# A product-key expert layer: the first 36 blocks of U as plain fp32 matmuls, the low parts of U from block 36 on GpSimd, the row products spread from there

## The chip, the core and the metric

One NeuronCore of a Trainium2 chip runs the whole step. Its engines are TensorE (PE; PEld is its weight load), VectorE (DVE), ScalarE (ACT), GpSimd (POOL) and SyncE (SP, here a DMA queue only). The metric is the device time of one execution in microseconds (us), as the median of several runs. All tensors are float32 in HBM.

## The reference, cut to what the change touches

Two trunk layers over 384 tokens: 128 prompt tokens and 256 sample tokens, 1024 wide. Each layer is an attention mixer and then a PEER expert retrieval, which is where everything below happens. There are 128 x 128 = 16384 experts per layer; each token picks 16 of them in each of 8 heads.

```python
def peer_ffn(h, w_q, sub_k1, sub_k2, u_tab, v_tab):
    q = (xt @ w_q).reshape(n_tok, PEER_HEADS, PEER_DKEY)
    s1 = jnp.einsum('thd,nd->thn', q[..., :half], sub_k1)
    s2 = jnp.einsum('thd,nd->thn', q[..., half:], sub_k2)
    v1, i1 = lax.top_k(s1, PEER_TOPK)
    v2, i2 = lax.top_k(s2, PEER_TOPK)
    ...
    top_s, pos = lax.top_k(cand_s, PEER_TOPK)
    idx = jnp.take_along_axis(cand_i, pos, axis=-1)
    g = jax.nn.softmax(top_s, axis=-1)
    def chunk(args):
        u = jnp.take(u_tab, ic, axis=0)
        act = jax.nn.gelu(jnp.einsum('chkd,cd->chk', u, xc), approximate=False)
        return jnp.einsum('chk,chkd->cd', gc * act, jnp.take(v_tab, ic, axis=0))
```

## The kernel before, in words

The engines run five programs written out by hand, which meet only at semaphores. Per layer the expert part has these stages.

**Queries and picks.** `retrieve` on PE (L839) streams 16 blocks of `w_q`, DVE's `retrieve` (L1589) finds the top 16 of each half (`top16`), forms the 256 sums per head (L1630), takes their top 16 (`winners`), and turns positions into expert numbers (`pairs`, L1641 to L1659) and softmax gates (`gates`). It does this first for the prompt's tokens, which ends with the semaphore `p_rows` (L1677), and then for the sample's, which ends with `picked` (L1681).

**The sample's 256 tokens are computed densely.** U and V are cut into 128 blocks of 128 experts, 512 KB each. `hidden(b)` (PE, L890) multiplies block b of U with all 256 tokens, `gelu(b)` (ACT, L1124) evicts the result. `build(p)` (PE, L873) makes the gate matrix from one-hot rows that DVE writes (`one_hots`, L1691) and that need `picked`; `part(p)` (ACT, L1134) evicts it. `product(b)` (DVE, L1711) multiplies gate and activation, and `outer(b)` (PE, L896) multiplies the result with block b of V in plain fp32 and accumulates in PSUM. PSUM has no room for everything, so the order is:

- Stage A, blocks 0 to PLAIN - 1 = 47: `hidden` alone; the activations go to HBM (`gelu_half`). Then `picks` (L860) waits for `picked`.
- Stage B, blocks 48 to 63: `hidden(b)` and two `build` of 32 matmuls in all.
- Stage O, `outer(0)` to `outer(63)`; from the 32nd on each with one `build`. The activations are fetched back from HBM.
- Stage C, blocks 64 to 127: `hidden(b + 1)`, a `build` in the first half of them, `outer(b)`.

`hidden` uses a split: ACT rounds the loaded block to an fp32r high part (`high`, L1017), POOL or DVE subtracts to get the low part (`low`, L499 and L1721), and `parts` (L626, three matmuls at L628 to L630) multiplies high by high, high by low and low by high. So a block is 8 x 3 matmuls of 256 columns. Blocks go through a ring of RING = 4 slots (raw, high and low). The set `raw` (L282) lists the chunks that are not split; until now those are V's. SP's `load` (L401) refills a slot when its low part is made (`lo_done`), or, for a chunk in `raw`, when PE has used it (`used`).

The low parts in stages A and B: POOL makes those of blocks 4 to 51 in `experts` (L540), after `ahead` made 0 to 3; DVE makes 52 to 63 between its one-hots, and all of the second half.

**The prompt's 128 tokens are computed by gathers.** For pick r, POOL's `gather(l, r)` (L531) fetches with one indirect DMA the U row (r < 128) or V row of that pick for each of the 128 tokens, 512 KB, into one of ROWS = 6 row buffers; a gather waits until the buffer's last user is done (`row_used`). DVE's `dot(k)` (L1730) multiplies and sums a U row with the token's features HP; after 128 of them ACT takes the gelu (`p_dots`, L1185), DVE multiplies with the gates (`weigh`), and `accumulate(k)` (L1741) adds the V rows. DVE does one dot in each of the 16 blocks of stage B, 3 in every 2 blocks of stage O, the last 16 in the first 8 blocks of stage C, and all accumulations from block 73 to the end.

The features that all this reads: `features` (DVE L1339, ACT L1037, POOL L514) writes the layer's input in fp32 to HF, rounds it to `x_hi` and subtracts to `x_lo`. HF lies at the start of the arena, where `retrieve` puts its scores soon after.

## Time and profile before

| | us |
|---|---|
| median of 3 runs | 2933.95 (2921.36 to 2942.88) |
| the profiled execution | 2944.07 |
| its span, first to last instruction | 2942.2 |
| PE busy in the span | 2668.6 (91%) |
| DVE busy | 1974.5 (67%) |
| POOL busy | 1425.9 (48%) |

The profiled execution is 1.87 us longer than its span and 10 us above the median. A busy PE is one with a matmul in its pipeline; the granted clock says at which of its two levels (0.5 is 1.2 GHz, 1.0 is 2.4 GHz) it ran. A plain fp32 matmul stands in the trace as two records. "L903" is line 903 of the kernel; a bracket at the end of a timeline row is the idle time before it and what ended it.

### The profile page before, as it was taken

The page shows a single profiled execution, that of the slowest core. Times are in us where ns is not written, and L with a number is a line of the kernel's source. Part 1 is how long each engine was busy: PE and PEld are TensorE (multiplying, and loading weights), DVE is VectorE, ACT ScalarE, POOL GpSimd, SP SyncE. Part 2 cuts the span into 40 slices and gives each one's busy share as a digit, 9 for nine tenths or more (in the row PEclk, how much of TensorE's full clock was granted, in tenths as well). Part 3 has the DMA queues.
Part 4 walks back from the last instruction along what each step waited for, and adds up shares of the span by engine and source line. Part 5 has one row for each costly group of instructions (what it writes and reads, how often), then busy time and mean ns, then how long its engine had stood idle before and what let it go on. Part 6 is the DMA issues. An engine that isn't in the chain of part 4 may idle for free.

```text
span 2942.2 us, 38986 instructions
## 1 busy us (share of the span) xinstructions
PE 2668.6 (91%) x14882; PEld 1975.3 (67%) x14882; DVE 1974.5 (67%) x3947; ACT 851.6 (29%) x1471; POOL 1425.9 (48%) x840
## 2 busy tenths in 40 slices
PE   6788769988999999999969996999799999999995
PEld 2655559978845577766647665998784456677663
DVE  2446446998657767767663445599875776677666
ACT  2356534442200022222234633354220001222222
POOL 3647545991254434445545803499214443344552
PEclk9899889998999999999979967999899999999998
DMA  6475423774599978889944802377459997788994
GB/s 239 120 162 157 150 65 111 214 240 143 186 395 370 325 276 289 298 316 371 351 147 116 230 8 67 102 203 241 147 161 380 383 322 278 267 312 295 372 359 162
DMA packets 223699, 686.36 MB, mean 233 GB/s; under 512 B 32827, under 2 KB 65995, under 8 KB 223002
## 3 DMA queue, kind: packets, MB, share of 16 engines
q1 hardware_dynamic: 145216, 398.52, 41.2%
q0 software_dynamic: 77728, 284.98, 27.6%
q8 instruction: 120, 1.97, 0.3%
q14 instruction: 65, 0.53, 0.1%
q10 hardware_dynamic: 570, 0.36, 0.0%
HBM read 663.97 MB, written 23.69 MB: 234 GB/s over the span
## 4 chain that ended last, share of the span: by engine, by line
PE 67%; DVE 18%; DMA 9%; POOL 2%; issue 2%; ACT 2%; SPq 0%; ACTq 0%; DVEq 0%; POOLq 0%
PE ps L903 26%; PE ps L886 8%; PE ps L628 8%; PE ps L629 8%; PE ps L630 8%; DMA ring<-in_u 5%; POOL ring_lo L502 2%; DMA ring<-in_v 2%; PE ps L772 2%; DVE arena L1656 2%; PE ps L791 2%; DVE arena L1652 2%; DMA ring<-in_w_mod 1%; DVE ss L1637 1%; DVE arena L1658 1%
## 5 line engine op out<-in xcount | busy, mean ns | idle before, releaser
L903 PE MATMUL ps<-ring,arena 128*128 128x512 f32 x2048 | 934.6, 603 | 13.8 <-DVE arena L1719 10.4
L502 POOL TENSOR_TENSOR ring_lo<-ring,ring_hi 128x1024 fp32r<-128x1024 f32 x268 | 698.1, 2625 | 359.9 <-ACT ring_hi L1021 359.2
L628 PE MATMUL ps<-x_hi,ring_hi 128*128 128x256 f32 (+1 forms) x2304 | 723.9, 314 | 17.0 <-POOL ring_lo L502 8.2
L629 PE MATMUL ps<-x_lo,ring_hi 128*128 128x256 f32 (+1 forms) x2304 | 668.1, 290 | 0.0
L903 PEld LDWEIGHTS ps<-ring,arena 128*128 128x128 f32 x2048 | 380.4, 193 | 427.6 <-issue 407.9
L630 PE MATMUL ps<-x_hi,ring_lo 128*128 128x256 f32 (+1 forms) x2304 | 667.3, 290 | 0.0
L1021 ACT ACTIVATE ring_hi<-ring 128x1024 fp32r<-128x1024 f32 x420 | 442.4, 1057 | 683.7 <-DMA ring<-in_u 546.6
L537 POOL DMA_INDIRECT arena<-in_u_rows,arena x256 | 301.4, 1177 | 562.5 <-DVE arena L1733 530.6
L537 POOL DMA_INDIRECT arena<-in_v,arena x256 | 367.4, 1435 | 421.2 <-DVE arena L1747 327.3
L628 PEld LDWEIGHTS ps<-x_hi,ring_hi 128*128 128x128 f32 x2304 | 444.0, 193 | 54.7 <-issue 38.0
L629 PEld LDWEIGHTS ps<-x_lo,ring_hi 128*128 128x128 f32 x2304 | 444.0, 193 | 28.2 <-issue 28.2
L630 PEld LDWEIGHTS ps<-x_hi,ring_lo 128*128 128x128 f32 x2304 | 443.0, 192 | 0.0
L1724 DVE TENSOR_TENSOR ring_lo<-ring,ring_hi 128x1024 fp32r<-128x1024 f32 x152 | 186.0, 1224 | 262.1 <-ACT ring_hi L1021 257.8
L1747 DVE SCALAR_TENSOR_TENSOR arena<-arena 128x1024 f32<-128x1024 f32 x254 | 325.6, 1282 | 16.2 <-DVE arena L1747 0.9
L1733 DVE CUSTOM_DVE_ANT_0 arena<-arena 128x1024 f32<-128x1024 f32 x256 | 305.9, 1218 | 0.0
L886 PEld LDWEIGHTS ps<-arena 128*128 128x128 f16 x3072 | 264.6, 157 | 45.6 <-issue 41.8
L886 PE MATMUL ps<-arena 128*128 128x32 f16 (+1 forms) x3072 | 281.9, 262 | 6.9 <-ACT arena L1143 6.9
L1143 ACT ACTIVATE arena<-ps 128x256 f32<-128x256 f32 (+1 forms) x192 | 86.4, 450 | 562.5 <-PE ps L886 533.7
L1719 DVE SCALAR_TENSOR_TENSOR arena<-arena 128x256 f32<-128x256 f32 x256 | 107.8, 422 | 163.1 <-DMA arena<-gelu_half 142.6
L1132 ACT ACTIVATE arena<-ps 128x256 f32<-128x256 f32 x256 | 97.9, 382 | 375.3 <-PE ps L630 371.5
L1706 DVE TENSOR_TENSOR arena<-arena 128x1024 f16<-128x1024 f16 x192 | 133.5, 696 | 32.9 <-PE ps L886 29.0
L628 PE MATMUL ps<-ring_hi,x_hi 128*128 128x512 f32 (+2 forms) x312 | 123.1, 395 | 15.4 <-DVE x_lo L1353 11.9
(210 smaller groups left out, 2648.6 us busy)
## 6 DMA issues: line engine op xcount, KB each, us to landing
ring<-in_u SPq DMA_DIRECT2D x256, 512.0 KB
ring<-in_v SPq DMA_DIRECT2D x256, 512.0 KB
ring<-in_w_mod SPq DMA_DIRECT2D x96, 512.0 KB
ring<-in_w_in SPq DMA_DIRECT2D x36, 512.0 KB
ring<-in_w_q SPq DMA_DIRECT2D x32, 512.0 KB
gelu_half<-arena SPq DMA_DIRECT2D x128, 128.0 KB
arena<-gelu_half SPq DMA_DIRECT2D x128, 128.0 KB
ring<-in_w_out SPq DMA_DIRECT2D x16, 512.0 KB
```

The source lines that it names most:

```text
L502: pool.tensor_tensor(slot_lo[pos], slot[pos], f32(slot_hi[pos]), ALU.subtract).then_inc(lo_done(pos), 1)
L537: pool.indirect_dma_start(row[r % ROWS], None, table, bass.IndirectOffsetOnAxis(where[:, k:k + 1], axis=0)).then_inc(sem(f"row_in{r % ROWS ...
L628: mm(out, x[0], y[0], start=first, stop=False, skip_group_check=check)
L629: mm(out, x[0], y[1], start=False, stop=False, skip_group_check=check)
L630: return mm(out, x[1], y[0], start=False, stop=last, skip_group_check=check)
L886: ins = mm(ps[:, bank, width * t:width * t + width], OA[:, p % 2, :, t], ob[:, j, :, t], start=(j == 0), stop=(j == 1))
L903: ins = mm(ps[:, t + 3 * q, :], GL[:, b % GLS, P * t - P:P * t], slot[c % RING][:, 512 * q:512 * q + 512], start=(b == 0), stop=(b == KEYS ...
L1021: fn(slot_hi[pos], slot[pos], ACT.Copy).then_inc(hi_done(pos), 1)
L1706: tt(OA[:, p % 2], it(0, KEYS), IOT[:, :, :], ALU.is_equal)
L1724: tt(slot_lo[pos], slot[pos], f32(slot_hi[pos]), ALU.subtract).then_inc(lo_done(pos), 1)
L1733: dve.tensor_tensor_reduce(row[k % ROWS], row[k % ROWS], HP, 1.0, 0.0, ALU.mult, ALU.add, HSEL[:, k:k + 1]).then_inc(sem("row_used"), 1)
L1747: stt(HP, x, WSEL[:, k:k + 1], HP, ALU.mult, ALU.add).then_inc(sem("row_used"), 1)
```

## The change

PLAIN is 36. Blocks 0 to 35 of U are added to `raw`; `hidden` multiplies them as plain fp32 with the unrounded features, in 8 matmuls that stand as 16 records. HF has a second place for the expert part, over the row buffers 3 to 5 (`HFS[1]`), and stays there until block 35 is multiplied. ACT makes no high part and nobody a low part for these blocks. POOL makes the low parts of blocks 36 to 63; DVE makes none before block 64. Stage B is now blocks 36 to 63: blocks 36 to 51 with two builds each, 52 to 63 with none.

POOL's order in `experts` is now: wait for `p_rows`, three gathers, low parts 36 to 39, wait until block 35 is used, three gathers, then each low part 40 to 63 followed by one gather (two from block 56 on), then the other gathers. DVE does one dot per block in 36 to 51 and two in 52 to 63 (40 in stage B), the other 88 evenly over stage O, so that `p_dots` is signalled before stage C; `weigh` and the accumulations begin at block 65, 128 over 62 blocks in place of 54. ACT's exponentials move from blocks 18 and 38 to 12 and 29, the prompt's gelu from block 72 to 64, the norm's rows from before gather 208 to before gather 216.

```diff
-PLAIN = SPILL - PAIRS // 2
+PLAIN = 36
+HF_ROW = 3
-POOL_LOWS = 52
-        HF = ar(0, KC * TOK).rearrange("p (k t) -> p k t", k=KC)
+        HFS = [ar(at, KC * TOK).rearrange("p (k t) -> p k t", k=KC) for at in (0, Q_ROWS + HF_ROW * D)]
-            raw.update(range(c0 + SPILL, c0 + 2 * SPILL), range(c0 + 130, c0 + 256, 2), (c0 + 255,))
+            raw.update(range(c0, c0 + PLAIN), range(c0 + SPILL, c0 + 2 * SPILL), range(c0 + 130, c0 + 256, 2), (c0 + 255,))
...
             def experts(l):
                 c0 = start["uv", l]
-                for b in range(RING, 31):
+                pool.wait_ge(sem("p_rows"), l + 1)
+                for r in range(HF_ROW):
+                    gather(l, r)
+                for b in range(PLAIN, PLAIN + RING):
                     low(c0 + b)
-                pool.wait_ge(sem("p_rows"), l + 1)
-                for b in range(31, POOL_LOWS):
-                    if b - 31 < ROWS:
-                        gather(l, b - 31)
+                pool.wait_ge(used((c0 + PLAIN - 1) % RING), turn_of(c0 + PLAIN - 1))
+                for r in range(HF_ROW, ROWS):
+                    gather(l, r)
+                r = ROWS
+                for b in range(PLAIN + RING, SPILL):
                     low(c0 + b)
-                for r in range(ROWS, 2 * P):
-                    if r == 208:
+                    for _ in range(2 if 2 * (b - RING - PLAIN) >= PAIRS else 1):
+                        gather(l, r)
+                        r += 1
+                for r in range(r, 2 * P):
+                    if r == 216:
...
-                    columns_of(u_chunk(l, b), ps[:, bank, 0:STOK], P)
+                    if b >= PLAIN:
+                        columns_of(u_chunk(l, b), ps[:, bank, 0:STOK], P)
+                        return
+                    c = u_chunk(l, b)
+                    wait_loaded(pe, c)
+                    for k in range(KC):
+                        ins = mm(ps[:, bank, 0:STOK], slot[c % RING][:, P * k:P * k + P], HFS[1][:, k, P:],
+                                 start=(k == 0), stop=(k == KC - 1))
+                    ins.then_inc(used(c % RING), 1)
...
                 for b in range(PLAIN, SPILL):
                     hidden(b, 6 + b % 2)
-                    build(2 * (b - PLAIN))
-                    build(2 * (b - PLAIN) + 1)
+                    if 2 * (b - PLAIN) < PAIRS:
+                        build(2 * (b - PLAIN))
+                        build(2 * (b - PLAIN) + 1)
...
-                    if b + RING < SPILL:
+                    if PLAIN <= b + RING < SPILL:
                         high(u_chunk(l, b + RING))
-                    if b == 18:
+                    if b == 12:
                         exponents(0, 0, P)
-                    if b == 38:
+                    if b == 29:
                         exponents(1, P, STOK)
...
                 for b in range(PLAIN, SPILL):
-                    one_hots(2 * (b - PLAIN))
-                    one_hots(2 * (b - PLAIN) + 1)
-                    if b + RING < SPILL:
-                        low(u_chunk(l, b + RING))
-                    dot(dots)
-                    dots += 1
+                    more = 2 * (b - PLAIN) < PAIRS
+                    if more:
+                        one_hots(2 * (b - PLAIN))
+                        one_hots(2 * (b - PLAIN) + 1)
+                    for _ in range(1 if more else 2):
+                        dot(dots)
+                        dots += 1
+                early = dots
...
-                    for _ in range(2 - b % 2):
+                    while dots < early + (P - early) * (b + 1) // SPILL:
                         dot(dots)
                         dots += 1
+                dve.wait_ge(sem("row_used"), at["row_used"] + P)
+                dve.tensor_copy(ss[:, 25:26], HSEL[:, P - 1:P]).then_inc(sem("p_dots"), 1)
...
-                    if b == SPILL + 9:
+                    if b == SPILL + 1:
                         weigh()
-                    while b >= SPILL + 9 and sums < P and 54 * sums < P * (b - SPILL - 8):
+                    while b >= SPILL + 1 and sums < P and 62 * sums < P * (b - SPILL):
                         accumulate(sums)
                         sums += 1
```

## Rows read from the trace of the kernel before

**Rows 1.** The page: the chain that ended last, by engine.

```profile
PE 67%; DVE 18%; DMA 9%; POOL 2%; issue 2%; ACT 2%; SPq 0%; ACTq 0%; DVEq 0%; POOLq 0%
```

**Rows 2.** Stretches A, wait, B, O, C, layer 1's C: length, PE, PEld, DVE, ACT, POOL, clock.

```profile
506.30:654.80 148.50, 140.78 (x1155) 138.81 (x1153) 147.05 (x340) 73.23 (x105) 137.34 (x53) 1.00 0.74 222
654.80:679.20 24.40, 6.14 (x31) 6.14 (x30) 21.91 (x19) 2.59 (x5) 10.14 (x3) 0.58 0.38 108
679.20:786.20 107.00, 107.00 (x874) 106.10 (x872) 83.89 (x165) 36.22 (x59) 15.04 (x16) 0.98 0.52 157
...
788.80:1043.50 254.70, 253.98 (x1010) 128.19 (x1011) 178.17 (x388) 12.86 (x32) 116.38 (x96) 0.99 0.96 353
1043.50:1499.20 455.70, 450.18 (x2586) 318.66 (x2583) 317.49 (x418) 103.41 (x168) 200.54 (x141) 1.00 0.86 313
...
2450.10:2912.00 461.90, 453.64 (x2598) 320.77 (x2596) 319.84 (x422) 100.79 (x166) 198.91 (x141) 0.99 0.84 307
```

**Rows 3.** Timeline of PE, layer 0: picks, first builds of stage B, last builds, first outer products.

```profile
673.08 1.51 PE L866 MATMUL ps<-const,arena 128*128 128x128 f32 x6 [18.26 <-DVE arena L1667]
679.25 4.10 PE L886 MATMUL ps<-arena 128*128 128x64 f16 x32
...
782.16 4.09 PE L886 MATMUL ps<-arena 128*128 128x64 f16 x32
788.79 61.66 PE L903 MATMUL ps<-ring,arena 128*128 128x512 f32 x136 [2.53 <-DVE arena L1719]
```

**Rows 4.** Timeline of ACT in stage A: gelu, high part, next gelu.

```profile
535.39 0.38 ACT L1132 ACTIVATE arena<-ps 128x256 f32<-128x256 f32 x1 [1.55 <-PE ps L630]
535.67 1.05 ACT L1021 ACTIVATE ring_hi<-ring 128x1024 fp32r<-128x1024 f32 x1
538.27 0.38 ACT L1132 ACTIVATE arena<-ps 128x256 f32<-128x256 f32 x1 [1.55 <-PE ps L630]
```

**Rows 5.** Plain fp32 of 512 columns: the page's group (mean ns), and five records in the timeline.

```profile
L903 PE MATMUL ps<-ring,arena 128*128 128x512 f32 x2048 | 934.6, 603 | 13.8 <-DVE arena L1719 10.4
...
1385.56 2.31 PE L903 MATMUL ps<-ring,arena 128*128 128x512 f32 x5
```

**Rows 6.** Timeline of DVE in stage A.

```profile
542.81 2.17 DVE L1637 COPY ss<-arena 128x8 f32<-128x8 f32 x1
...
550.43 4.38 DVE L1656 TENSOR_TENSOR arena<-arena 128x2048 f32<-128x2048 f32 x1
...
577.92 0.15 DVE L1677 COPY ss<-ss 128x1 f32<-128x1 f32 x1
...
616.82 12.46 DVE L1637 COPY ss<-arena 128x16 f32<-128x16 f32 x1
...
662.79 4.30 DVE L1652 TENSOR_TENSOR arena<-arena,const 128x2048 f32<-128x2048 f32 x1
667.12 2.29 DVE L1656 TENSOR_TENSOR arena<-arena 128x2048 f32<-128x2048 f32 x1
```

**Rows 7.** Timeline of POOL: a gather between two low parts, seven low parts, a gather among gathers.

```profile
604.61 0.95 POOL L537 DMA_INDIRECT arena<-in_u_rows,arena  x1 [0.16 <-issue]
...
612.68 16.56 POOL L502 TENSOR_TENSOR ring_lo<-ring,ring_hi 128x1024 fp32r<-128x1024 f32 x7
...
796.58 0.94 POOL L537 DMA_INDIRECT arena<-in_u_rows,arena  x1 [0.30 <-issue]
```

**Rows 8.** Timeline of DVE in stage B: low part, dot, the next block's low part.

```profile
729.54 1.22 DVE L1724 TENSOR_TENSOR ring_lo<-ring,ring_hi 128x1024 fp32r<-128x1024 f32 x1 [1.03 <-ACT ring_hi L1021]
730.69 1.22 DVE L1733 CUSTOM_DVE_ANT_0 arena<-arena 128x1024 f32<-128x1024 f32 x1
...
736.35 1.23 DVE L1724 TENSOR_TENSOR ring_lo<-ring,ring_hi 128x1024 fp32r<-128x1024 f32 x1 [1.04 <-ACT ring_hi L1021]
```

**Rows 9.** A load's issue on SP's queue, and ACT waiting for its landing.

```profile
563.88 0.33 SPq L408 DMA_DIRECT2D ring<-in_u  x1
...
567.85 1.06 ACT L1021 ACTIVATE ring_hi<-ring 128x1024 fp32r<-128x1024 f32 x1 [0.32 <-DMA ring<-in_u]
```

More of the change, by code:

```diff
@@ L507, in split @@
                 for c in range(first, min(last, total)):
-                    low(c)
+                    if c not in raw:
+                        low(c)
             def ahead(stage, first=0, last=None):
@@ L1025, in done @@
                 act.wait_ge(used(c % RING), turn_of(c))
-                if c + RING < total:
+                if c + RING < total and c + RING not in raw:
                     high(c + RING)
@@ L1046, in features @@
                     for k in range(4):
-                        ins = fn(HF[:, 4 + k, r], ps[:, 2 * t + 1, P * k:P * k + P], ACT.Identity,
+                        ins = fn(HFS[w][:, 4 + k, r], ps[:, 2 * t + 1, P * k:P * k + P], ACT.Identity,
                                  scale=modv[:, l, 3 * w + 1, 4 + k, COND[t]:COND[t] + 1],
@@ L1051, in features @@
                     act.wait_ge(sem("h_act"), since("h_act", n) + t + 1)
-                    fn(xh[:, 4:8, r], HF[:, 4:8, r], ACT.Copy).then_inc(sem("xhi_act"), 1)
+                    fn(xh[:, 4:8, r], HFS[w][:, 4:8, r], ACT.Copy).then_inc(sem("xhi_act"), 1)
             def gate_row(n, m, bank):
```

21 lines of the change are left out of this document (7 added, 14 removed).

## The prediction

> **What bounds the kernel now.** I read the chain of waits first: two thirds of what ends last is PE, DVE has 18% and DMA 9% [rows 1]. An average like that hides stages with different limits, so next came the busy time by stretch, for one layer (the other repeats it). In stage A, from 506.3 us, DVE is busy for 147 of 148.5 us and POOL for 137, and PE is then idle for 18 of 24 us at a granted clock of 0.58 [rows 2]. The timeline names the wait: the picks' transposes start at 673.08 after 18.26 us idle that ended with DVE's line 1667, the sample's gates [rows 3]. So stage A is bounded by DVE's top-k chain, and PE merely fills the time with 48 blocks of U. In stages B, O and C it is the other way round: PE is busy for 107.0 of 107.0, 254.0 of 254.7 and 450.2 of 455.7 us [rows 2]. There whatever adds PE time adds to the end. The question is thus what the change puts into A, where PE time is free until DVE is done, and into B, where it isn't. I work in us of layer 0, whose first U block starts at 506.3 and whose first outer product at 788.79 [rows 3].
>
> **PE in stage A: 36 plain blocks.** A split block takes 2.88 us from gelu to gelu [rows 4]. A plain block is 16 records of 256 columns; no such shape stands in the trace. Five records of 512 columns take 2.31, the last with its mean of 0.60 in the pipeline, so they follow each other by (2.31 - 0.60)/4 = 0.43 [rows 5]. Halved that is 0.215 for 256 columns, a block 3.44; at most, with no saving from the shorter record, 6.9. Since the records of 512 follow each other without a gap I take a value close to the half, 3.47: plain fp32 is *dearer* on PE than the split by 0.6 us. 36 blocks are 125 us, so PE is through at 631.4. Block b + 4's load now waits for PE, not for a low part, and the store of block b's activations stands behind block b + 7's load on SP's queue. From issue to use a load takes 4.0 us [rows 9]; the store behind it and a gelu of 0.38 [rows 4] make it some 4.9 (an estimate), and the product that needs it comes two blocks = 6.9 us later. I cost this at nothing; the cover is 2 us per block.
>
> **DVE in stage A: POOL out of the way.** The same DVE operation takes 2.29 us or 4.38, and a copy of 8 elements 2.17 or, elsewhere, of one element 0.15 [rows 6]: it sits through one of POOL's low parts, which take 16.56/7 = 2.37 each [rows 7]. Layer 0 has 17 such operations, from the one at 542.81 to the one at 662.79 [rows 6]. One copy of 16 elements takes 12.46 us [rows 6]; it began in POOL's seven low parts without a gap (612.68 to 629.24) and ended with them [rows 7]. After the change POOL has no low part to make until ACT rounds block 36, after gelu 32, near 622. So DVE gains 17 x 2.09 + 12.3 = 47.8 us, and `picked` comes at 673.1 - 47.8 = 625.3, just ahead of PE's 631.4. POOL's last four low parts of the stretch may take back two or three operations, up to the 6 us between the two. What is late next is PE itself. ACT's exponentials at blocks 12 and 29 (PE is there at about 551 and 610) come before the gates that need them.
>
> From picks to the first build the trace has 679.25 - 673.08 = 6.2 us [rows 3]. Part of that was at the low clock, but now low part 39 stands in DVE's way; I keep 6.2. First build: 637.6, 41.7 earlier than before.
>
> **Stage B, 16 blocks with builds.** The pitch of a block is 6.81 (736.35 - 729.54) [rows 8], PE's own. 15 pitches and the last builds' 4.1 [rows 3] end at 637.6 + 102.1 + 4.1 = 743.8. DVE had 1.03 us of slack per block; it loses the low part (1.15 from its start to the next) and with it the wait for ACT, and keeps 6.81 - 1.15 - 1.03 = 4.63 of dot and one-hots [rows 8]. POOL now makes a low part of 2.4 per block in the same time. If the two never exclude each other the pitch stays 6.81; if they always do, DVE needs 4.63 + 2.4 = 7.03. The nearest row is the 4.38, full exclusion of a two-input operation, so I take 7.03; the slack carries the first blocks, and 3 us are left: T = 746.8. The bounds are no loss at all and, with half of a gather's 0.94 locked too, a pitch of 7.5.
>
> The Trainium skill ("SBUF — State Buffer", section "SBUF: two separate sides") says that DVE operations with two SBUF inputs and GpSimd share a port pair as an exclusive lock for a whole instruction. The 4.38 beside 2.29 agrees, and by it the half-precision one-hots and the dots, which no row here shows beside a low part, are locked out as well: the pitch of 7.03 and not 6.81, and a sum 3 us larger per layer than by the rows of PE alone.
>
> **Stage B, 12 blocks without builds: what is late next.** These blocks stood in stage A, where they cost nothing; now PE waits for each. On PE they take 12 x 2.88 = 34.6. But each needs its low part from POOL, and POOL has two gathers behind each from block 56 on: 2.4 + (0.16 + 0.95) + (0.30 + 0.94) = 4.75 [rows 7], plus 0.25 for a dot in the port, so 5.0. DVE has only dots here and its rows lie ready. Low part 56 can start when block 52 is off PE (T + 2.9) and ACT has done gelu and high part (0.38 + 1.05, [rows 4]): T + 4.4. Seven pitches later low part 63 starts, 2.4 later it ends, and block 63 takes 2.9: T + 44.7 = 791.5. Bounds: 34.6 if POOL kept up, 51.7 if each low part waits out most of a dot of 1.22 more [rows 8].
>
> From the last block's end to the first outer product there are 788.79 - 782.16 = 6.6 us of store and refetch [rows 3]. Before, 4.1 of these lay under the last two builds; now nothing lies over them. First outer product: 798.1, which is 9.3 later than before; for both layers +18.6. So the change trades 18 us of idle PE and the clock's fall against 0.6 x 36 = 21 us of dearer blocks, 10 us of waiting for POOL and 4 of lost cover.
>
> **Stages O and C.** PE's work is the same. Of the prompt's rows, 24 gathers and dots move from O and C into B (8 of them out of O, 16 out of C), and the accumulations run at 2.06 per block and not 2.37. The DMA share is 0.96 in O and 0.86 in C [rows 2]. What can come back is at most PE's idle time, 0.7 and 5.5 in layer 0 and 8.3 in layer 1's C [rows 2], and at least nothing. I take somewhat over half, 8 us for both layers. The wait for `p_dots` before stage C finds all dots done; `weigh` has the gelu at block 64 before it; gather 216 is released at the accumulation of block 104 (208 was at 103) and its wait is long over by then: nothing. ACT's 36 fewer high parts lie on an engine that is mostly idle: nothing.
>
> **Sum.** +18.6 - 8 = +10.6, so 2944.07 + 10.6 = 2954.7 for an execution like the profiled one. That one stood 10.1 above the median of the runs shown, 2933.95; on the median's scale I predict **2945**.
>
> **Rivals.**
> *POOL keeps up* (faster). No exclusion in B, gathers that overlap low parts: B ends at 743.8 + 34.6, first outer product at 785.0, -3.8 per layer, and O and C lose all idle time (-14.5): -22, 2912. For it: POOL is busy for only 15 of 107 us in B now [rows 2]. Against: the gathers' times above are POOL's own.
> *The port decides* (slower). The low parts now stand beside one-hots and dots in stage B, where PE depends on both. At a pitch of 7.4 in 15 blocks and 6.0 in the last eight it is +6 and +7 per layer more than my sum: +36 with half the relief, 2970. It decides as soon as DVE's 4.63 plus what POOL locks exceeds 6.81. For it: the 12.46 us copy. Against: ACT's rounding paces POOL, which leaves gaps.
> *The chain isn't freed* (the change doesn't do what it must). If DVE's waits aren't POOL's, `picked` stays at 673 and PE idles 42 us more per layer: +95, 3029. Against: the copy that ends with POOL's burst.
>
> **How the numbers follow.** Forecast 0.56, POOL keeps up 0.20, the port 0.19, the chain 0.05. A measurement of this kernel can tell about 1%, 29 us. Of the fast rival two fifths pass -29 with luck in C, plus a little of the forecast: faster 0.10. Half of the port's, all of the chain's and a little of the forecast: slower 0.17. Same 0.73. The forecast's own range is 2925 to 2962; the range over the cases reaches from just under the fast rival to just over the port's, 2908 to 2973, and leaves the chain's case out.
>
> **What would show it.** Right: L1637's copy well below 1 us and L1656 at 2.3; picks after block 35 with hardly any idle time; first build about 131 us after the first U block; plain blocks 3.47 apart; in the last eight blocks of B, PE waiting for POOL's low part at a pitch of 5; first outer product 292 us after the first U block (now 282.5). Wrong: PE idle before the picks, a clock that falls inside B, or PE's idle time in C above today's.

## The result, and the profile after

The changed kernel takes 2975.99 us (median of 4 runs, 2972.05 to 2978.09) where the kernel before takes 2935.98 beside it: a ratio of 1.0139, 95% interval 1.0115 to 1.0163. It is slower by 1.4%. The profiled execution has a span of 2976.3 us, 34.1 more than the one before.

To split these 34.1 us I cut each layer at the gelu of U block 0, at the first outer product and at the end of stage C. (The mixer is the stretch from the end of layer 0's stage C to layer 1's first gelu.)

| us | before | after | difference |
|---|---|---|---|
| layer 0, first gelu to first outer product | 279.3 | 305.7 | +26.4 |
| layer 0, stages O and C | 710.4 | 701.6 | -8.8 |
| layer 1, first gelu to first outer product | 279.2 | 304.7 | +25.5 |
| layer 1, stages O and C | 716.6 | 701.0 | -15.6 |
| the four together | 1985.5 | 2013.0 | +27.5 |
| all the rest (mixer +4.4, ahead of block 0 +2.7, end -0.5) | 956.7 | 963.3 | +6.6 |

So the change lost 52 us ahead of the first outer products and won 24 behind them. The chain of waits has 79% PE now and 7% DVE (67 and 18 before, [rows 1]): DVE's top-k chain is off the path, and the time was lost all the same. The page after, its chain:

```profile
PE 79%; DVE 7%; DMA 6%; POOL 5%; ACT 1%; issue 1%; SPq 0%; ACTq 0%; DVEq 0%; POOLq 0%
```

The busy time by stretch, after (columns as in [rows 2]: length, then PE, PEld, DVE, ACT, POOL, granted clock, DMA share, GB/s). In order: stage A, picks to first build, the 16 blocks with builds, the 12 without, the wait for the first outer product, O, C, and layer 1's C.

```profile
509.00:634.90 125.90, 124.10 (x575) 108.89 (x574) 113.98 (x338) 23.81 (x47) 9.79 (x5) 1.00 0.66 192
634.90:644.80 9.90, 3.70 (x31) 3.48 (x29) 3.86 (x7) 4.54 (x8) 7.17 (x5) 0.91 0.88 295
644.80:757.90 113.10, 110.69 (x874) 109.73 (x875) 100.14 (x159) 38.71 (x62) 57.97 (x33) 0.92 0.52 176
757.90:808.30 50.40, 39.61 (x288) 38.27 (x286) 30.56 (x38) 12.78 (x21) 44.44 (x27) 0.90 0.85 281
808.30:817.90 9.60, 0.05 (x1) 0.08 (x1) 5.47 (x10) 0.31 (x1) 7.77 (x7) 0.60 1.03 395
817.90:1072.70 254.80, 254.80 (x1020) 129.91 (x1021) 169.95 (x373) 13.41 (x34) 103.85 (x90) 0.99 0.95 346
1072.70:1519.50 446.80, 444.89 (x2573) 316.93 (x2571) 299.41 (x385) 103.67 (x167) 180.97 (x124) 1.00 0.82 299
2498.50:2946.60 448.10, 447.07 (x2576) 317.50 (x2574) 298.96 (x387) 101.17 (x165) 180.69 (x124) 1.00 0.82 296
```

Stage A is as the change wants it: PE busy for 124 of 126 us, POOL for 10 where it was busy for 137 [rows 2]. Then come three stretches in which PE is not busy: 6.2 us lost before the first build, 10.8 in the blocks without builds, 9.6 before the first outer product. Here is DVE in stage A, three rows from its timeline: the copy that took 2.17 us and the product that took 4.38 [rows 6] now take 0.17 and 2.29, and the last gate ends at 625.41 (624.99 + 0.42), before PE is through.

```profile
543.31 0.17 DVE L1654 COPY ss<-arena 128x8 f32<-128x8 f32 x1
...
546.83 2.29 DVE L1673 TENSOR_TENSOR arena<-arena 128x2048 f32<-128x2048 f32 x1
...
624.99 0.42 DVE L1684 TENSOR_TENSOR arena<-arena,ss 128x256 f32<-128x256 f32 x1
```

What stands between the picks and the builds is seen on three engines. ACT's timeline (blocks 37 to 39 rounded, then the three copies of the picks):

```profile
631.92 1.06 ACT L1038 ACTIVATE ring_hi<-ring 128x1024 fp32r<-128x1024 f32 x1 [1.69 <-DMA ring<-in_u]
...
635.60 1.06 ACT L1038 ACTIVATE ring_hi<-ring 128x1024 fp32r<-128x1024 f32 x1 [2.35 <-DMA ring<-in_u]
...
638.93 1.06 ACT L1038 ACTIVATE ring_hi<-ring 128x1024 fp32r<-128x1024 f32 x1 [2.00 <-DMA ring<-in_u]
639.90 0.91 ACT L1180 ACTIVATE arena<-ps 128x256 f16<-128x256 f32 x3
```

DVE's timeline (first step after the gates, and the last one-hot row of the second build), and PE's (picks, first three builds, first outer product):

```profile
640.84 1.72 DVE L1705 CAST arena<-arena 128x256 f16<-128x256 f32 x1 [15.43 <-ACT arena L1180]
...
646.07 3.23 DVE L1726 TENSOR_TENSOR arena<-arena 128x512 f16<-128x512 f16 x1
```

```profile
634.92 0.82 PE L874 MATMUL ps<-const,arena 128*128 128x128 f32 x6
644.81 2.15 PE L894 MATMUL ps<-arena 128*128 128x64 f16 x16 [6.21 <-DVE arena L1726]
649.35 2.14 PE L894 MATMUL ps<-arena 128*128 128x64 f16 x16 [2.40 <-DVE arena L1726]
656.51 4.09 PE L894 MATMUL ps<-arena 128*128 128x64 f16 x32
...
817.85 12.71 PE L919 MATMUL ps<-ring,arena 128*128 128x512 f32 x22 [9.66 <-DVE arena L1736]
```

The picks are made at 635.7, but their copies stand in ACT's order behind the rounding of block 39, which waits for its load, and the gelu of block 35 before it stands behind block 38's. DVE, ready since 625.4, sits idle for 15.43 us. In the blocks without builds POOL is busy for 44.4 of the 50.4 us (timeline of one cycle and some of the next, then PE's group of the stretch: busy, mean ns, idle before it and what ended it):

```profile
765.46 0.95 POOL L538 DMA_INDIRECT arena<-in_u_rows,arena  x1 [0.16 <-issue]
...
767.67 2.41 POOL L502 TENSOR_TENSOR ring_lo<-ring,ring_hi 128x1024 fp32r<-128x1024 f32 x1
770.24 0.95 POOL L538 DMA_INDIRECT arena<-in_u_rows,arena  x1 [0.16 <-issue]
771.49 1.89 POOL L538 DMA_INDIRECT arena<-in_u_rows,arena  x1 [0.30 <-issue]
773.41 2.67 POOL L502 TENSOR_TENSOR ring_lo<-ring,ring_hi 128x1024 fp32r<-128x1024 f32 x1
...
801.01 2.50 POOL L502 TENSOR_TENSOR ring_lo<-ring,ring_hi 128x1024 fp32r<-128x1024 f32 x1
```

```profile
L636 PE MATMUL ps<-x_hi,ring_hi 128*128 128x256 f32 x96 | 29.5, 308 | 10.7 <-POOL ring_lo L502 10.7
```

And where PE had waited, its granted clock was lower: 0.50 in one stretch and 0.69 on the mean in another, again from the windows view.

```profile
643.00:656.70 13.70, 9.49 (x58) 9.14 (x59) 12.22 (x22) 1.19 (x2) 6.33 (x5) 0.50 0.79 278
...
786.00:824.00 38.00, 22.34 (x104) 17.95 (x105) 25.57 (x36) 2.43 (x5) 32.78 (x23) 0.69 0.96 340
```

### The profile page after: what moved, and what is told of

It is laid out like the page before. It is cut to its first block, busy times and chain, and to the rows that moved or that the text cites. A ratio compares the mean times of both kernels' runs of the same rounds, so it can differ in the third digit from the quotient of the medians.

```text
span 2976.3 us, 37686 instructions
## 1 busy us (share of the span) xinstructions
PE 2715.8 (91%) x14306; PEld 1998.8 (67%) x14306; DVE 1923.4 (65%) x3923; ACT 781.4 (26%) x1399; POOL 1278.1 (43%) x792
## 4 chain that ended last, share of the span: by engine, by line
PE 79%; DVE 7%; DMA 6%; POOL 5%; ACT 1%; issue 1%; SPq 0%; ACTq 0%; DVEq 0%; POOLq 0%
PE ps L919 29%; PE ps L636 8%; PE ps L637 8%; PE ps L894 8%; PE ps L638 8%; PE ps L908 8%; POOL ring_lo L502 4%; DMA ring<-in_w_mod 2%; PE ps L780 2%; DMA ring<-in_u 2%; PE ps L799 2%; POOL arena L538 1%; PE ps L789 1%; PE ps L647 1%; PE ps L863 1%
## 5 line engine op out<-in xcount | busy, mean ns | idle before, releaser
L919 PE MATMUL ps<-ring,arena 128*128 128x512 f32 x2048 | 926.2, 600 | 22.8 <-DVE arena L1736 22.7
L502 POOL TENSOR_TENSOR ring_lo<-ring,ring_hi 128x1024 fp32r<-128x1024 f32 x220 | 538.0, 2458 | 570.3 <-ACT ring_hi L1038 569.7
L636 PE MATMUL ps<-x_hi,ring_hi 128*128 128x256 f32 (+1 forms) x1728 | 566.7, 328 | 20.7 <-POOL ring_lo L502 20.5
L1038 ACT ACTIVATE ring_hi<-ring 128x1024 fp32r<-128x1024 f32 x348 | 366.6, 1057 | 652.0 <-DMA ring<-in_u 507.8
L637 PE MATMUL ps<-x_lo,ring_hi 128*128 128x256 f32 (+1 forms) x1728 | 510.1, 295 | 0.0
L638 PE MATMUL ps<-x_hi,ring_lo 128*128 128x256 f32 (+1 forms) x1728 | 509.2, 295 | 0.0
L636 PEld LDWEIGHTS ps<-x_hi,ring_hi 128*128 128x128 f32 x1728 | 338.3, 196 | 54.6 <-issue 52.4
L637 PEld LDWEIGHTS ps<-x_lo,ring_hi 128*128 128x128 f32 x1728 | 338.3, 196 | 29.4 <-issue 29.4
L638 PEld LDWEIGHTS ps<-x_hi,ring_lo 128*128 128x128 f32 x1728 | 337.5, 195 | 0.0
L908 PE MATMUL ps<-arena,ring 128*128 128x256 f32 x1152 | 249.5, 379 | 2.9 <-ACT arena L1149 2.9
L908 PEld LDWEIGHTS ps<-arena,ring 128*128 128x128 f32 x1152 | 218.6, 190 | 33.2 <-ACT arena L1149 3.7
```

The source lines that it names most:

```text
L502: pool.tensor_tensor(slot_lo[pos], slot[pos], f32(slot_hi[pos]), ALU.subtract).then_inc(lo_done(pos), 1)
L636: mm(out, x[0], y[0], start=first, stop=False, skip_group_check=check)
L637: mm(out, x[0], y[1], start=False, stop=False, skip_group_check=check)
L638: return mm(out, x[1], y[0], start=False, stop=last, skip_group_check=check)
L908: ins = mm(ps[:, bank, 0:STOK], slot[c % RING][:, P * k:P * k + P], HFS[1][:, k, P:], start=(k == 0), stop=(k == KC - 1))
L919: ins = mm(ps[:, t + 3 * q, :], GL[:, b % GLS, P * t - P:P * t], slot[c % RING][:, 512 * q:512 * q + 512], start=(b == 0), stop=(b == KEYS ...
```

## The experiments

My theory after this reading: the loss sits in the seams (picks to first build, the uncovered last blocks with GpSimd's gathers, the refetch) and the gain behind them comes from the spread of the row products alone. The rivals: the plain blocks and the low parts on GpSimd cost the time as such, through PE's longer blocks or the port; and the gain comes from fewer splits.

All runs in one table: time and ratio to the kernel before with its interval; from the first gelu to the first outer product, both layers; and the two layers' U and V stages together (before 1985.5). The last column is the one to compare, for a reason that the end of this section gives.

| run | median us | ratio | to first outer | U and V stages |
|---|---|---|---|---|
| changed kernel | 2975.99 | 1.0139 [1.0115, 1.0163] | 305.7, 304.7 | 2013.0 |
| copies first | 2949.15 | 1.0104 [1.0044, 1.0165] | 300.4, 301.2 | 2006.5 |
| no late gathers | 2941.02 | 1.0046 [1.0009, 1.0082] | 284.5, 288.5 | 1990.6 |
| idle low parts | 2980.08 (one run) | | 316.2, 317.8 | 2038.4 |
| spread alone | 2905.69 | 0.9928 [0.9899, 0.9957] | 278.0, 276.9 | 1965.4 |
| gathers held | 2975.42 | 1.0137 [1.0100, 1.0173] | 305.1, 305.3 | 2023.3 |
| builds last | 2946.32 | 1.0041 [1.0015, 1.0067] | 297.8, 295.3 | 1996.8 |
| first 16 plain | 2914.00 | 0.9927 [0.9894, 0.9961] | 273.8, 272.6 | 1953.3 |
| first 24 plain | 2917.72 | 0.9945 [0.9912, 0.9978] | 276.9, 274.9 | 1962.6 |
| product first | 2955.05 | 1.0093 [1.0063, 1.0124] | 304.4, 302.7 | 2012.8 |
| first 16, rows later | 2902.88 | 0.9913 [0.9875, 0.9950] | 273.3, 271.4 | 1950.6 |
| builds last, one row | 2927.89 | 0.9999 [0.9970, 1.0029] | 279.1, 279.8 | 1978.3 |
| held and product first | 2967.59 | 1.0126 [1.0088, 1.0164] | 299.9, 299.2 | 2009.2 |

**The seam at the picks.** The copies of the picks before the rounding of block 39.

```diff
                     gelu(b, 6 + b % 2)
-                    if PLAIN <= b + RING < SPILL:
-                        high(u_chunk(l, b + RING))
...
+                    if PLAIN <= b + RING < SPILL:
+                        high(u_chunk(l, b + RING))
                     if 0 <= 2 * (b - PLAIN) < PAIRS:
```

> The changed kernel, but after block 35 ScalarE evicts the three picks before it makes the high part of block 39, whose load waits until PE has used block 35. Theory (the step from raw to split blocks costs time because the picks stand behind that load): the first build comes about 3.5 us sooner after the picks' transposes (now 9.9 us), in both layers, and with a shorter idle time some of the slow-clock blocks after it go: 2964 to 2970 us against the changed kernel's 2976. Rival (GpSimd's low parts and the port decide when the first build starts): 2976 as before.

From picks to the first build it was 8.3 and 8.5 us (9.9 and 10.1 in the changed kernel), to the first outer product 5.3 and 3.5 less. This order on ACT is one part of the seam, worth under 2 us directly where 3.5 had been expected. The median is 27 us lower, but the U and V stages of the profile only 6.5: most of the rest lies in the mixer there (402 us, 421 in the changed kernel), which the end of this section takes up. Why the seam stays this long is argued from the order of the program: the copies still come after the gelu of block 35, which waits behind the rounding of block 38.

**The late gathers.** No gather behind the low parts of blocks 56 to 63, and of the 24 dots beside blocks 52 to 63 only six stay, one each beside 52 to 57.

```diff
-                    for _ in range(2 if 2 * (b - RING - PLAIN) >= PAIRS else 1):
+                    for _ in range(0 if 2 * (b - RING - PLAIN) >= PAIRS else 1):
...
-                    for _ in range(1 if more else 2):
+                    for _ in range(1 if 2 * (b - PLAIN) < PAIRS + 12 else 0):
```

> The changed kernel, but GpSimd issues no gather between the low parts of blocks 56 to 63; 18 of the 24 dots that stood beside blocks 52 to 63 move to the 64 outer products. Theory (in the twelve blocks without builds PE waits for GpSimd, which has two gathers behind each low part): these blocks take about 37 us and not 50.4, PE's wait for low parts goes, the clock stays up; the outer products get 1.66 row products each and may lose up to 5 us to DMA: 2952 to 2962 us. Rival (PE or its clock is the limit there, or DVE's dots): the stretch stays at 48 us or more, 2972 to 2980.

The 12 blocks took 34.6 and 35.6 us from the last build to block 63's gelu where they had taken 50.4 and 50.1: the 34.6 of PE's own time. The first outer product came 21 and 16 us sooner. Stage O took some 6.5 us longer per layer, as the gathers now stand there. The U and V stages took 22.4 us less, the largest effect of an edit to a single seam. It belongs to the gathers and the dots together: they were taken out in one edit.

**The port in stage A.** 32 subtractions that nobody reads, on GpSimd beside blocks 4 to 35, where the low parts had been.

```diff
+                for b in range(RING, 31):
+                    idle_low(b)
                 pool.wait_ge(sem("p_rows"), l + 1)
```

> The changed kernel, but GpSimd makes 32 subtractions of the old size (two 128x1024 operands) into unused low slots beside blocks 4 to 35, one for each block. Theory (VectorE's top-k chain was held up by GpSimd's low parts through a shared port): the sample's gates come 30 to 40 us later and PE idles that long before the picks in each layer: 3035 to 3060 us. Rival (the chain got shorter for another reason, such as fewer semaphores or less DMA): the gates come when they come in the changed kernel, 2970 to 2985.

The gates ended 31 us later (144.4 us after the first gelu, 113.2 without), and the product of 2.29 us above takes 4.31 again (a row of DVE's timeline there):

```profile
637.00 4.31 DVE L1686 TENSOR_TENSOR arena<-arena 128x2048 f32<-128x2048 f32 x1
```

So the wait is GpSimd's. But the total rose by 25 us only, not by 60 and more: PE and the loads were now ahead of the picks, the first build followed them after 5.2 and 5.6 us, and the first 16 blocks took 106 and 107 us instead of 113 and 111.5. That is the seam's price seen from the other side.

**The spread alone.** The kernel before with the rows' products spread as in the change, and nothing else: two dots in each block of stage B, all dots done with stage O, accumulations from block 65.

```diff
-                    dot(dots)
-                    dots += 1
+                    for _ in range(2):
+                        dot(dots)
+                        dots += 1
...
-                    while b >= SPILL + 9 and sums < P and 54 * sums < P * (b - SPILL - 8):
+                    while b >= SPILL + 1 and sums < P and 62 * sums < P * (b - SPILL):
```

> The kernel before, with the row products alone spread: two dots and no longer one beside each of blocks 48 to 63, all dots done by the last of the first 64 outer products, accumulations from block 65 on at 128 over 62 blocks. Blocks of U are split as before. Theory (what came back in the second half, 9 and 16 us in the two layers, comes from spreading the gathers alone): stages O and C lose their stalls as in the changed kernel, stage B pays 0 to 3 us per layer for the second dot: 2910 to 2922 us, faster than before. Rival (the stalls went because everything before got later or because DVE makes fewer low parts): 2930 to 2940.

Faster than the kernel before, by 20 us in the U and V stages: 16.5 in O and C (710.4 and 716.6 became 704.6 and 705.9) and 3.6 ahead of them. This part of the change is a gain by itself; what remains of the changed kernel costs 48 us (2013.0 - 1965.4).

**The seam at the first outer product.** Three runs. First the gathers after the 40th held back until the second product:

```diff
                 for r in range(r, 2 * P):
+                    if r == 40:
+                        pool.wait_ge(sem("w_ready"), since("w_ready", l) + 2)
```

> The changed kernel, with GpSimd's gathers from the 41st on held back until the second product of stage O is made. If the burst of gathers at the seam is what makes the refetch of the activations late, the way from the gelu of block 63 to the first outer product falls from 9.6 and 11.0 us to about 6.5 to 7.5, with stages O and C as they were: about 6 us less in all, some 2970. If the refetch is late for another reason (its own round trip through HBM, the half clock of the last blocks), it stays at 9.6 to 11 and the time stays within 3 us of the changed kernel's, or above it if the gathers are then late in O.

A miss for the theory: 11.1 and 10.6 us from gelu 63 to the first outer product, as long as in the changed kernel (9.6 and 11.0), and stages O and C took 7.6 and 2.6 us longer. DVE's timeline in the changed kernel shows a second cause (dots, then the first two products, which start as the last dot ends):

```profile
810.84 1.23 DVE L1750 CUSTOM_DVE_ANT_0 arena<-arena 128x1024 f32<-128x1024 f32 x1 [3.29 <-DMA arena<-in_u_rows,arena]
...
816.14 1.23 DVE L1750 CUSTOM_DVE_ANT_0 arena<-arena 128x1024 f32<-128x1024 f32 x1 [0.72 <-DMA arena<-in_u_rows,arena]
817.29 0.08 DVE L1750 DVE_READ_ACCUMULATOR2_ANT arena<- 128x1 f32 x1
817.29 0.75 DVE L1736 SCALAR_TENSOR_TENSOR arena<-arena 128x256 f32<-128x256 f32 x2
```

The product stands behind four dots whose rows arrive late. What that costs can be read beside the first fetch of the activations: in the changed kernel it is issued at 809.05 and lands 6.4 us later, and the product follows 1.8 us after that. With the gathers held it is issued at 799.11 and lands after 5.1 us, and the product follows 0.9 us later. So the dots are a small part. A larger one stands in SP's timeline of that run (the last store of activations, then the first fetches):

```profile
794.98 0.32 SPq L452 DMA_DIRECT2D gelu_half<-arena  x1
799.11 5.03 SPq L461 DMA_DIRECT2D arena<-gelu_half  x4
```

The first fetch waits until the store of block 60, which used the same buffer, has landed: 4.1 us after the last store is issued, where it was 0.4 in the changed kernel (2.0 in its layer 1). None of the three edits aims at this. The dots of blocks 62 and 63 were moved behind the product:

```diff
-                    for _ in range(1 if more else 2):
+                    for _ in range(1 if more else 2 if b < SPILL - 2 else 0):
```

> The changed kernel, with no dots beside blocks 62 and 63: VectorE's four last dots of stage B come after the first products of stage O. With the gathers held back the way from the gelu of block 63 to the first outer product stayed at 10.6 to 11 us, and there VectorE's first product began in the moment in which its 40th dot ended, not when the activations were back. If that order is what makes the seam, the way falls to 6 to 7.5 us (the store and the refetch alone), and the sum to some 5 to 8 us below the changed kernel's. If it is the refetch after all, it stays above 9.

A miss again: 10.9 and 9.7 us. Now the product waited for the activations, beside the burst of gathers (DVE's timeline there):

```profile
805.55 0.43 DVE L1736 SCALAR_TENSOR_TENSOR arena<-arena 128x256 f32<-128x256 f32 x1 [9.75 <-DMA arena<-gelu_half]
```

The fetch was issued 3.6 us after the last store there, and took 6.2. Both edits together; the hold now begins two gathers sooner, with the 39th, which it can only because no dot ahead of the second product needs those rows any more:

> The changed kernel with both of the edits that did nothing alone: GpSimd's gathers from the 39th on held back until the second product, and no dots beside blocks 62 and 63. With the gathers held back, the first product stood behind four dots whose rows came late; with the dots moved, it waited 9.75 us for the activations, beside the burst of gathers. If these are two causes of one wait, each enough by itself, the way from the gelu of block 63 to the first outer product falls to 6 to 7.5 us now (6.4 in the kernel before, 7.2 and 8.1 in the run without any gathers or dots beside the last blocks), 3 to 4 us per layer. If it stays above 9, a third cause is there, such as the last blocks' own late stores.

7.8 and 7.4 us, and in DVE's timeline:

```profile
807.66 0.42 DVE L1738 SCALAR_TENSOR_TENSOR arena<-arena 128x256 f32<-128x256 f32 x1 [6.79 <-DMA arena<-gelu_half]
```

The fetch took 2.6 us now, with no gather issued beside it, but it was again issued only 4.1 us after the last store. So the wait is a chain of three parts, in layer 0 (changed kernel, gathers held, product first, both):

| us | changed | held | first | both |
|---|---|---|---|---|
| last store to first fetch | 0.4 | 4.1 | 3.6 | 4.1 |
| first fetch, issue to landing | 6.4 | 5.1 | 6.2 | 2.6 |
| landing to first product | 1.8 | 0.9 | 0.1 | 0.1 |

Both edits together are worth 2 to 4 us per layer: in layer 0 the fetch and the dots give back 3.8 and 1.7 us, and the store takes 3.7. (In layer 0 the 7.8 is just above what was expected.) The hold could not begin as early with the dots in place, so the two edits can't be told apart further, and an edit that lets the store of block 60 land sooner was not tried.

**The order of stage B.** The changed kernel with the 12 blocks without builds first and the builds beside blocks 48 to 63, with two gathers and two dots beside each of those (and one dot beside every second of the 12); then the same with one of each.

```diff
+BUILDS = SPILL - PAIRS // 2
...
-                    if 2 * (b - PLAIN) < PAIRS:
-                        build(2 * (b - PLAIN))
-                        build(2 * (b - PLAIN) + 1)
+                    if b >= BUILDS:
+                        build(2 * (b - BUILDS))
+                        build(2 * (b - BUILDS) + 1)
...
-                    for _ in range(2 if 2 * (b - RING - PLAIN) >= PAIRS else 1):
+                    for _ in range(2 if b >= BUILDS else 0):
```

> The changed kernel with stage B in another order: blocks 36 to 47 without builds come first (no gathers between their low parts), blocks 48 to 63 with two builds each come last (two gathers and two dots beside each). The plain blocks, the low parts on GpSimd and the 40 early dots all stay. If the changed kernel is slower for its seams (picks to first build with nothing to multiply, GpSimd's gathers between the last low parts, the uncovered refetch), all three are covered here: picks at 123 us after the first gelu, 12 blocks at 2.9, some 5 us for the late loads of blocks 36 to 39, 16 blocks at 6.8, 2.5 to the first outer product: 274 to 278 us against 305, and 2910 to 2925 in all. If it is the plain fp32 blocks and GpSimd's low parts as such (PE time, port), the first outer product stays above 290 and the time above 2945.

> The run with the builds beside the last blocks, with one gather and one dot beside each of blocks 48 to 63 in place of two. There the pitch of the build blocks was 8.1 us and not 6.8: two gathers wait for the dots and stand ahead of the next low part, and the next one-hots of VectorE wait for that low part to end. With one of each GpSimd and VectorE both fit into PE's 6.8: 16 blocks take 107 to 110 us (129 to 130 there), the first outer product comes at 274 to 279 us (295 to 298 there), stage O takes some 5 us more for the 18 dots that move into it, and the time is 2905 to 2926. If the low parts on GpSimd as such slow the build blocks, the pitch stays near 8 and the time near 2946.

With two, the 16 build blocks took 129 and 130 us, 8.1 each, and the numbers are those of the rival. But its reason is not: a new wait had come in the place of the seams. POOL's timeline, then DVE's, in one block of it:

```profile
718.83 1.70 POOL L539 DMA_INDIRECT arena<-in_u_rows,arena  x1 [2.98 <-DVE arena L1751]
720.83 0.96 POOL L539 DMA_INDIRECT arena<-in_u_rows,arena  x1 [0.30 <-issue]
721.81 2.40 POOL L503 TENSOR_TENSOR ring_lo<-ring,ring_hi 128x1024 fp32r<-128x1024 f32 x1
```

```profile
719.63 0.41 DVE L1721 TENSOR_TENSOR arena<-arena 128x512 f16<-128x512 f16 x1
...
721.35 3.16 DVE L1721 TENSOR_TENSOR arena<-arena 128x512 f16<-128x512 f16 x1
```

The gathers wait for the dots, the low part stands behind the gathers, and the next one-hots sit out the low part (0.41 us becomes 3.16): a loop over two engines. With one gather and one dot per block it is gone: 112.1 us for the 16 blocks, a little over what was expected, nearly all pitches 6.75 to 6.82 and only the first 11.8 and 12.1, and the first outer product at 279.1 and 279.8, as in the kernel before. So ahead of the first outer product 36 plain blocks and all low parts on GpSimd cost *nothing* against the kernel before once the seams are covered, and they win nothing either. In layer 0 the picks come 41.4 us earlier; 36.4 of that go to the 12 blocks that now stand between the picks and the first build (42.5 us from one to the other, 6.2 before), and 5.0 to the blocks with builds (112.1, 107.0 before). Against the spread alone the U and V stages are still 12.9 us longer: 4 ahead of the first outer products, 9 in stages O and C, into which ten more dots per layer fall.

**Fewer plain blocks.** The spread alone with only the first 16, or the first 24, blocks plain; stage B as in the kernel before.

```diff
-            raw.update(range(c0 + SPILL, c0 + 2 * SPILL), ...
+            raw.update(range(c0, c0 + FIRST), range(c0 + SPILL, c0 + 2 * SPILL), ...
```

> The kernel before, with the row products spread (as in the run of that part alone), and only the first 16 blocks of U plain; blocks 16 to 47 stay split in stage A, GpSimd makes the low parts up to block 51 and the builds stay beside blocks 48 to 63. By the theory that a plain block costs PE 0.57 us and that DVE's chain, freed of GpSimd's low parts while they last, needs no more than PE does: PE through stage A at 16 x 3.45 + 32 x 2.88 = 147 plus some 3 for the late loads, DVE's chain at 55 + 58 x 1.47 = 140, picks at 148 to 152 us after the first gelu (123 with 36, 167 with none), first outer product at 261 to 267 against 277 with the spread alone, stages O and C as there: about 2880 (2868 to 2892). If the low parts, once they start, hold the chain as long as before, picks stay at 160 to 167 and the time at 2895 to 2907.

> As the run with the first 16 blocks plain, with 24. If PE is already the later one with 16 blocks, eight more plain blocks cost 8 x 0.57 = 4.6 us per layer: picks some 5 us later than with 16, and 9 us more in all. If DVE's chain is still the later one with 16, the picks come earlier or at the same time, and the time is the same or less.

> The run with the first 16 blocks plain, with the six gathers at low parts 31 to 36 as in the kernel before, so that GpSimd begins with low part 16 at once in place of waiting for the prompt's rows and gathering three of them. There PE lost 8.3 us behind GpSimd's low parts, at the step from plain to split blocks. If the gathers ahead of the first low parts cost it, picks come at 148 to 152 us after the first gelu (156.6 there), the first outer product at 264 to 268 (273 there), and the time is some 10 us lower than that run's, 2893 to 2906 at the ratio to before of 0.988 to 0.991. If it is the late loads of the first split blocks (a plain block's slot is refilled only when PE has used it), picks stay at 155 to 157 and the time the same.

Picks came at 156.6 us with 16 (163.6 in the kernel before, 148 to 152 expected), and at 162.1 and 160.1 with 24, and the time with 16 was 2914 where 2868 to 2892 had been expected. PE is the later one in both: eight more plain blocks made the picks 3.5 to 5.5 us later, as expected. The 5 us that were missing are PE's wait at the step from plain to split blocks, 8.3 us behind GpSimd's low parts. Letting GpSimd start those at once did not help (picks at 156.1 and 156.4): the cause is further up. In ACT's timeline of that last run the rounding of block 19 waits 3.57 us for its load, which is issued only when PE has used block 15; and POOL's shows low parts 17 and 18 at 3.86 us each, beside DVE's chain.

```profile
553.15 1.06 ACT L1032 ACTIVATE ring_hi<-ring 128x1024 fp32r<-128x1024 f32 x1 [0.98 <-DMA ring<-in_u]
...
558.71 1.06 ACT L1032 ACTIVATE ring_hi<-ring 128x1024 fp32r<-128x1024 f32 x1 [3.57 <-DMA ring<-in_u]
```

```profile
551.97 7.72 POOL L504 TENSOR_TENSOR ring_lo<-ring,ring_hi 128x1024 fp32r<-128x1024 f32 x2 [1.87 <-ACT ring_hi L1032]
```

A third thing stands there: ACT's exponentials at block 12, with two table loads of 1.28 us, take from 547.65 to 550.57, just ahead of the rounding of block 17. Which of the three weighs most was not tried. All the same this is the shortest in the U and V stages, 1950.6: 34.9 less than the kernel before and 14.8 less than the spread alone. In the medians the two can't be told apart (0.9913 and 0.9928, overlapping intervals). The likely reason is the mixer of layer 1. It took 402 to 403 us in the profiles of "copies first", "idle low parts" and "spread alone" and 417 to 424 in all others, the kernel before among them. The windows view, 100 us of it in "spread alone" and then in "first 16, rows later":

```profile
1690.00:1790.00 100.00, 85.77 (x399) 62.03 (x399) 55.33 (x151) 38.36 (x88) 18.59 (x10) 0.91 0.12 39
```

```profile
1680.00:1780.00 100.00, 96.54 (x362) 68.38 (x363) 39.95 (x131) 31.68 (x83) 10.67 (x6) 0.71 0.10 34
```

From the same place in the program PE does 399 instructions in one and 362 in the other, at a granted clock of 0.91 and 0.71. No part of the change reaches this stretch. It moves a time by up to some 20 us. The profiles show this for one execution of each kernel; of the others only the granted clock of the whole run is known, and the time goes with it: of the 12 runs of "first 16, rows later" the shortest, 2885.2 us, had 0.96 and the longest, 2918.3, had 0.947. Further, the four runs of the changed kernel lie close together, while 10 runs each of "gathers held" and "product first", with almost the same U and V stages, reach from 2946.6 to 2983.9. So 27.5 us is the surer size of the change than 34 or 40.

## Why the prediction was wrong

The direction of the sum was right (+10.6 was worked out, from seams that no longer have cover), its size was not. "Same" was the wrong outcome, given 0.73 with some 29 us as what a measurement can tell: the medians lie 40 us apart. The sum failed at four terms, all between the picks and the first outer product: the wait from the picks to the first build (+3.7 us in layer 0), the first blocks with builds (+3.8), POOL's pace in the last 12 blocks (+5.7) and the refetch (+3.0). O and C failed the other way (-16.4 in both layers). Term by term, layer 0:

| step | predicted | measured | miss |
|---|---|---|---|
| 36 plain blocks | 125 | 126.4 | +1.4 |
| picks to first build | 6.2 | 9.9 | +3.7 |
| 16 blocks with builds | 109.2 | 113.0 | +3.8 |
| 12 blocks without | 44.7 | 50.4 | +5.7 |
| refetch | 6.6 | 9.6 | +3.0 |
| first outer product later than before, both layers | +18.6 | +51.9 | +33.3 |
| O and C, both layers | -8 | -24.4 | -16.4 |

*Plain blocks: right.* The page has 249.5 us for the records of 72 of them, 3.47 each; the halved 512-column record was the right row. *DVE's chain: right.* The gates end at 625.41, forecast 625.3. That the two agree so closely is luck: the first U block began 2.2 us later than before (508.53, 506.31), so the chain took 116.9 us from there where 119.0 were forecast. The run with idle low parts brings the waits back. The Trainium skill's rule ("SBUF — State Buffer", section "SBUF: two separate sides") agrees with both runs, and with the 3.16 us of a half-precision one-hot beside a low part, which no row before the change showed.

*"I keep 6.2": wrong.* I saw that low part 39 stood in DVE's way and not that the copies of the picks stand on ACT behind roundings that wait for loads. Putting the copies ahead of one rounding gave back 1.6 of the 3.7 us; the rest is argued. *"I cost this at nothing; the cover is 2 us per block"* holds between plain blocks and fails at the step to split ones, where the load is followed by a rounding and a low part before PE can use it: ACT's waits of 1.69, 2.35 and 2.00 us, and 3.57 in the last run.

*The port in the 16 blocks: wrong place.* I took 7.03 for the pitch and 3 us of loss; from the third block on nearly all are 6.75 to 6.80, so whatever DVE loses beside the low parts fits into its slack. The loss is in the first two, 11.7 and 8.19: there a one-hot ends only behind low part 40 (3.23 us) when PE has nothing else, and the granted clock is 0.50 from 643.0 to 656.7.

*The last 12 blocks: right mechanism, mis-sized.* POOL does pace them, at 5.56 us per low part from 767.67 to 801.01 ((801.01 - 767.67)/6) and not 5.0. Low parts took up to 3.14 us and gathers 0.95 to 1.89 beside DVE's dots, where I had 2.4 and 0.94. I had named the clock's fall in B as a sign of error, but had put no price on it: PE is busy for 39.6 us where the blocks need 34.6.

*The refetch: wrong.* I carried over 6.6 us as its length with nothing over it, and did not ask what else was queued at that moment: four dots ahead of the product on DVE, which cost 1.8 us, and gathers beside the fetch, at a DMA share of 1.03, with which it took 6.4 us and without them 2.6.

*O and C: mis-sized.* "At most PE's idle time" was no bound. The 2048 records of the outer products are busy for 926.2 us in the page after and 934.6 before [rows 5], and of layer 0's 8.8 us 4.3 are idle time of PE and 4.5 are time that the page counted as busy. What held PE there was not traced. And most of the gain needs no plain block: the spread alone has 16.5 of the 24.4.

*The change to the median's scale* took off 10 us for the profiled execution before. The mixer's clock, which moves both by as much, was not in the range.

Of the rivals, "the port decides" came nearest in the time. Its own terms, 18.6 + 2 x 13 and half of the relief, give +41 and 2975; the 2970 has the whole relief in it. That this meets the measured time is luck, for in the 16 blocks with builds its pitch of 7.4 did not come (6.8 did), and the picks and the refetch are not in it; only the last eight blocks went its way in part (5.56 of its 6.0); "POOL keeps up" fell with the 10.7 us of PE behind L502; "the chain isn't freed" fell with the 0.17 us copy.

## What to carry to other kernels

Work that is moved from under a wait must find new cover at its new place: the same 12 blocks took 50 us per layer at the end of stage B, after 10 us from the picks to the first build; at its start the two together took 42.5 us. The refetch lost its cover with them. At a seam, list for every engine what stands in its order ahead of the first instruction of the next stage, and what that waits for; a wait with several causes hardly moves when one is removed. Try the parts of a change one by one: here one part alone was a gain of 0.7%, hidden under the other's loss.

## What was not expected of the hardware

- DVE slows GpSimd too, not only the other way. A low part that began at 762.16, 0.34 us behind a dot, took 3.14 us where others take 2.4; a dot that began at 778.73, 0.30 us behind a low part, took 3.30 where others take 1.22. A gather's issue of 0.95 us took 1.89 when it began at 771.49, 0.14 us behind a dot; the one that began at 765.46, 0.04 us ahead of a dot, kept its 0.95, and the dot its 1.22. DVE's timeline of the changed kernel, then POOL's:

```profile
761.82 1.22 DVE L1750 CUSTOM_DVE_ANT_0 arena<-arena 128x1024 f32<-128x1024 f32 x1
...
765.50 1.22 DVE L1750 CUSTOM_DVE_ANT_0 arena<-arena 128x1024 f32<-128x1024 f32 x1 [2.45 <-DMA arena<-in_u_rows,arena]
...
771.35 1.23 DVE L1750 CUSTOM_DVE_ANT_0 arena<-arena 128x1024 f32<-128x1024 f32 x1 [4.62 <-DMA arena<-in_u_rows,arena]
...
778.73 3.30 DVE L1750 CUSTOM_DVE_ANT_0 arena<-arena 128x1024 f32<-128x1024 f32 x1
```

```profile
762.16 3.14 POOL L502 TENSOR_TENSOR ring_lo<-ring,ring_hi 128x1024 fp32r<-128x1024 f32 x1 [1.74 <-ACT ring_hi L1038]
...
778.43 2.52 POOL L502 TENSOR_TENSOR ring_lo<-ring,ring_hi 128x1024 fp32r<-128x1024 f32 x1
```

- Half-precision operations of DVE, 0.41 us alone, took 3.16 and 3.23 us beside a GpSimd subtraction. That they are held up the prediction had expected; that they need not begin behind it, it had not. The one at 721.35 began 0.46 us ahead of the low part at 721.81, during the issue of a gather, and ended 0.3 us behind the low part all the same.
- The granted clock is 0.50 at the start of stage B (643.0 to 656.7), after 9.9 us in which PE was busy for 3.7, and is 0.69 on the mean from 786 to 824, while PE waited for GpSimd again and again.
- The clock in 100 us of layer 1's mixer was granted at 0.71 in one profile and 0.91 in another at the same place of the program; the whole mixer took 422 us in the first and 402 in the second.
